# A hybrid decoder step on one core: the shift rows move to another buffer, and Y0's evacuation to VectorE

**Profile.** The page is one execution under the profiler, slowest core; times in us unless marked ns, Lnnn a source line. Parts: engine busy times, 40 slices in busy tenths (PEclk is TensorE's granted clock), DMA queues, the critical chain, the costliest instruction groups (busy, mean ns, idle before and its releaser), DMA issues.

```text
span 1422.4 us, 18110 instructions
## 1 busy us (share of the span) xinstructions
PE 1318.1 (93%) x6813; PEld 615.4 (43%) x6813; DVE 389.2 (27%) x736; ACT 256.0 (18%) x466; POOL 73.5 (5%) x44
## 2 busy tenths in 40 slices
PE   6999969898888999999999999999999999999995
PEld 5887846797734333333333223323223232233231
DVE  2043775964543111111111111111121111111113
ACT  2112433122102111111111111111111111111112
POOL 0000151450000000000000000000000000000000
PEclk9999988899896999999999999999999999999998
DMA  7446672013463999999999999999999999999994
GB/s 258 165 125 165 219 220 58 15 31 121 182 252 119 372 419 418 419 416 416 418 419 418 418 417 417 418 419 418 417 416 418 419 418 418 416 418 418 419 418 184
DMA packets 96692, 459.88 MB, mean 323 GB/s; under 512 B 11450, under 2 KB 13828, under 8 KB 63884
## 3 DMA queue, kind: packets, MB, share of 16 engines
q1 hardware_dynamic: 93172, 450.42, 79.1%
q0 software_dynamic: 1888, 5.34, 1.9%
q10 hardware_dynamic: 1600, 3.69, 0.8%
HBM read 454.27 MB, written 5.11 MB: 323 GB/s over the span
## 4 chain that ended last, share of the span: by engine, by line
PE 51%; DMA 21%; SPq 16%; DVE 4%; issue 4%; ACT 2%; POOL 1%; ACTq 0%; DVEq 0%; POOLq 0%
DMA ring<-in_w_gate_up 20%; PE ps L1618 11%; PE ps L1647 9%; SPq L475 9%; PE ps L1242 8%; SPq L478 6%; PE ps L1569 3%; PE ps L1374 3%; PE ps L1596 3%; PE ps L1502 2%; PE ps L1636 1%; PE ps L1217 1%; DVE ring L792 1%; PE ps L1443 1%; PE ps L1576 1%
## 5 line engine op out<-in xcount | busy, mean ns | idle before, releaser
L1618 PE MATMUL ps<-ring,work 128*64 128x512 f32 x2048 | 459.9, 599 | 25.0 <-DMA ring<-in_w_gate_up 25.0
L1618 PEld LDWEIGHTS ps<-ring,work 128*64 128x64 f32 x2048 | 138.8, 137 | 344.8 <-issue 264.2
L1647 PE MATMUL ps<-ring,work 128*64 128x512 f32 x1024 | 226.8, 596 | 0.0
L1155 DVE TENSOR_SCALAR work<-ps 128x512 f32<-128x512 f32 x32 | 22.1, 692 | 470.1 <-PE ps L1618 470.1
L1242 PE MATMUL ps<-work,ring 128*128 128x264 f32 x672 | 150.3, 386 | 0.5 <-DVE work L792 0.5
L1242 PEld LDWEIGHTS ps<-work,ring 128*128 128x128 f32 x672 | 127.8, 190 | 22.1 <-DVE work L792 0.6
L1647 PEld LDWEIGHTS ps<-ring,work 128*64 128x64 f32 x1024 | 70.7, 137 | 153.8 <-issue 127.8
L1175 DVE SCALAR_TENSOR_TENSOR work<-work 128x512 f32<-128x512 f32 x32 | 24.1, 752 | 330.7 <-ACT work L709 330.7
L700 ACT ACTIVATE work<-work 128x512 f32<-128x512 f32 x32 | 20.1, 629 | 477.9 <-DVE work L1155 477.9
L792 DVE TENSOR_TENSOR work<-work 128x512 f32<-128x512 f32 (+8 forms) x78 | 62.7, 804 | 48.4 <-ACT work L500 45.0
L1569 PE MATMUL ps<-work 128*64 128x512 f32 x264 | 65.7, 619 | 1.3 <-DVE work L1126 1.3
(11 more groups left out here) (246 smaller groups left out, 1003.5 us busy)
## 6 DMA issues: line engine op xcount, KB each, us to landing
ring<-in_w_gate_up SPq DMA_DIRECT2D x256, 1024.0 KB, 20.1
ring<-in_w_down SPq DMA_DIRECT2D x128, 1024.0 KB, 22.1
ring<-in_w_in SPq DMA_DIRECT2D x6, 3072.0 KB, 15.3
ring<-in_w_out SPq DMA_DIRECT2D x1, 4096.0 KB, 14.3
ring<-in_w_in SPq DMA_DIRECT2D x2, 1536.0 KB, 9.1
ring<-in_cache_k SPq DMA_DIRECT2D x16, 192.0 KB, 3.2
ring<-in_cache_v SPq DMA_DIRECT2D x16, 192.0 KB, 4.8
ring<-in_cache_k SPq DMA_DIRECT2D x8, 256.0 KB, 2.7
```

Source lines behind the costliest of these rows:

```text
L1618: last = mm(PS[bnk][g * 64:g * 64 + 64, :], lhs, UNIT[k][:, base + g * 512:base + (g + 1) * 512], start=False, stop=k == KD - 1)
L1647: last = mm(PS[BY][g * 64:g * 64 + 64, :], lhs, UNIT[u][:, w0:w0 + 512], start=False, stop=k == KD - 1)
```

**Timings so far.**

| | us |
|---|---|
| median of 3 runs | 1424.22 (1423.55 to 1425.91) |
| the profiled execution | 1424.22, its span 1422.4 |
| TensorE busy | 1318.1 (93%) |
| VectorE busy | 389.2 (27%) |
| ScalarE busy | 256.0 (18%) |
| GpSimd busy | 73.5 (5%) |

**Reference program.**

```python
h = rmsnorm(x, ln1); proj = h @ w_in                # qkv | rc (1792 columns) | gates
o_a = attend(q, k, v)                               # three dilated patterns, T5 bias
prev = concatenate([shift_prev, rc[:-1]])           # the previous token's rc
xr = rc + (prev - rc) * rwkv_mu
r, kr, vr, xw, xa, xg = split(xr)
decay = exp(-exp(-softplus(-(w0 + tanh(xw) @ w_decay_up)) - 0.5))
a = sigmoid(a0 + xa @ w_a_up); g = sigmoid(xg) @ w_g_up
wkv_T, y = rwkv_scan(...)                           # delta-rule state over the tokens
o_b = (groupnorm(y) + bonus) * g
x = x + (sigmoid(gate_a) * (o_a @ w_branch_a) + sigmoid(gate_b) * (o_b @ w_branch_b)) @ w_out
x = x + moe(rmsnorm(x, ln2))                        # top 4 of 32 experts
# also returned: k, v, wkv_T, and the last rc row of each request (prompt_shift, sample_shift)
```

**Patch.** Three edits. `shn` moves from the bytes of e[0] in WORK to those of `scanY` in RING; so ScalarE's wait for `st_sh` ahead of the decays goes, the clears of scanX and scanY move behind the copies into `shn`, the first being the instruction that signals `shn`, and VectorE waits for `st_sh` ahead of the clear of `scanY`, after which `scan_zero` is given. In GpSimd's queue the wait for `bias_rows` and the two B3 loads come ahead of the wait for `shn` and the two shift stores. And Y0 is emptied by VectorE, just ahead of Rp, instead of by ScalarE; the sum of the sample's y moves ahead of both, the clears of STd and STe and `diagonals(0)` behind them.

```diff
+        shn = view(RING, 15360, RC)
         scanY = view(RING, 15360, 4 * NCH, 2 * CH)
-        shn = view(WORK, 20744, RC)
...
-            act.wait_ge(S_("st_sh"), 32)
             A_.ready(nc.scalar.activation(r3(e[0]), cur, ACT.Exp, scale=-DECAY), "decays", 1)
...
-            act.wait_ge(S_("st_sv"), 32)
-            for g, (m, pr) in enumerate(GRP):
-                q = slice(pr * 64, pr * 64 + 64)
-                evacuate(f"Y0{m}{pr}", Y0[q, :, m * 128:m * 128 + 128], psum(f"Y0{m}{pr}", 4, 128)[q])
...
             pool.dma_start(bvec_d, bc(bvec[:H], 1, 128)).then_inc(S_("st_bv"), 16)
+            pool.wait_ge(S_("st_bv"), 16)
+            pool.dma_start(B3[:, :, 128:384], ...).then_inc(S_("ld_B3"), 16)
+            pool.dma_start(B3[:, :, 0:128], ...).then_inc(S_("ld_B3"), 16)
+
             pool.wait_ge(S_("shn"), 1)
             pool.dma_start(O["pshift"][0], shn[0:1, :]).then_inc(S_("st_sh"), 16)
             pool.dma_start(O["sshift"][0], shn[1:9, :]).then_inc(S_("st_sh"), 16)
-
-            pool.wait_ge(S_("st_bv"), 16)
-            pool.dma_start(B3[:, :, 128:384], ...).then_inc(S_("ld_B3"), 16)
-            pool.dma_start(B3[:, :, 0:128], ...).then_inc(S_("ld_B3"), 16)
...
             V.ready(v.memset(mcount, 0.0), "kv_zero", 1)
-            V(v.memset(scanX[:, :, 0:CH], 0.0))
-            V.ready(v.memset(scanY[:, :, 0:CH], 0.0), "scan_zero", 1)
...
-            V.ready(v.memset(mcount, 0.0), "shn", 1)
+            V.ready(v.memset(scanX[:, :, 0:CH], 0.0), "shn", 1)
+            dve.wait_ge(S_("st_sh"), 32)
+            V(v.memset(scanY[:, :, 0:CH], 0.0))
+            V.ready(v.memset(mcount, 0.0), "scan_zero", 1)
...
             dve.wait_ge(S_("st_out"), 16 * 6)
+            dve.wait_ge(S_("st_sh"), 32)
...
             V(v.memset(TT[64:128, :, :, 0:64], 0.0))
+            sample_sum("y", 1)
+            dve.wait_ge(S_("st_sv"), 32)
+            for kind in ("Y0", "Rp"):
+                for g, (m, pr) in enumerate(GRP):
+                    job = f"{kind}{m}{pr}"
+                    take(dve, job)
+                    q = slice(pr * 64, pr * 64 + 64)
+                    tok = slice(m * 128, m * 128 + 128)
+                    if kind == "Y0":
+                        V.free(v.tensor_copy(Y0[q, :, tok], psum(job, 4, 128)[q]), job)
+                    else:
+                        V.free(tt(Rp[q, :, tok], psum(job, 4, 128)[q], e[0][q, :, tok], ALU.add), job)
             V.ready(v.memset(STd, 0.0), "std_zero", 1)
             V.ready(v.memset(STe, 0.0), "std_zero", 2)
...
-            diagonals(0)
-            sample_sum("y", 1)
-            dve.wait_ge(S_("st_sv"), 32)
-            for g, (m, pr) in enumerate(GRP):
-                job = f"Rp{m}{pr}"
-                take(dve, job)
-                q = slice(pr * 64, pr * 64 + 64)
-                tok = slice(m * 128, m * 128 + 128)
-                V.free(tt(Rp[q, :, tok], psum(job, 4, 128)[q], e[0][q, :, tok], ALU.add), job)
...
+            diagonals(0)
             for job in STATE_JOBS:
...
-            after(dve, *[f"Y0{m}{pr}" for m, pr in GRP])
             V(v.tensor_copy(YT[:, :, 0:CH], Y0[:, :, 0:CH]))
```

More of the change, by code:

```diff
@@ L733, in _ @@
             pool.dma_start(bvec_d, bc(bvec[:H], 1, 128)).then_inc(S_("st_bv"), 16)
+            pool.wait_ge(S_("st_bv"), 16)
+            pool.dma_start(B3[:, :, 128:384], bass.AP(bvec_d.tensor, 127, [[NREL - 1, 128], [128 * NREL, H], [1, 256]])).then_inc(S_("ld_B3"), 16)
+            pool.dma_start(B3[:, :, 0:128], bass.AP(bvec_d.tensor, 255, [[NREL - 1, 128], [128 * NREL, H], [1, 128]])).then_inc(S_("ld_B3"), 16)
             pool.wait_ge(S_("shn"), 1)
@@ L736, in _ @@
             pool.dma_start(O["sshift"][0], shn[1:9, :]).then_inc(S_("st_sh"), 16)
-            pool.wait_ge(S_("st_bv"), 16)
-            pool.dma_start(B3[:, :, 128:384], bass.AP(bvec_d.tensor, 127, [[NREL - 1, 128], [128 * NREL, H], [1, 256]])).then_inc(S_("ld_B3"), 16)
-            pool.dma_start(B3[:, :, 0:128], bass.AP(bvec_d.tensor, 255, [[NREL - 1, 128], [128 * NREL, H], [1, 128]])).then_inc(S_("ld_B3"), 16)
             for b in range(NB):
```

**Forecast.** TensorE's projection queue was taken to bound the front part, whose delays reach the end undiminished through the DMA-bound experts. 23.9 + 0.9 + 2.0 = 26.8 us on 1424.2 gave 1451.0 us, range 1443 to 1455.

**Outcome.** New time over old: 1.0172, so slower.

The changed kernel takes 1448.12 us (median of 4 executions, 1447.64 to 1448.87); the kernel before, run on the same chip beside it, 1423.88 (1421.45 to 1425.91). The ratio is 1.0172, with a 95% interval of 1.0153 to 1.0190: 24.5 us slower, 21.8 to 27.1. The forecast was 1451.0, with 1443 to 1455 as its range. The profiled execution took 1447.65 us around a span of 1445.6; against the profiled execution before (1424.22) that is 23.4 us, where the sum said 26.8.

What follows compares the result with a forecast made beforehand.

Steps and rivals of the forecast that it cites:

- the sum: Whole kernel: 23.9 us at group 1's start, 0.9 for the clock, 2.0 in the state stage, 26.8 us slower.
- The removed wait: ScalarE ahead of the decays: dropping its wait gains nothing, since the stores landed by 123.5 and the decays start at 145.89.
- The stores' landing: GpSimd's queue: stores issued at 125.2 and 125.8 behind the B3 loads, landing at 136.2.
- Rival (a): GpSimd's queue: stores land at 128.2 to 133.2 without queueing behind B3; 1443 to 1448 us; chance 0.14.
- Rival (b): GpSimd's queue: stores take 33.9 us as the sample store did, landing at 159.7; 1474.5 us; chance 0.04.
- Rival (c): Ahead of lw0: early bias_rows lets stores land by about 108.5, so not slower; 1424 to 1426 us; chance 0.03.
- 3 us smaller: GpSimd's queue: by the prompt store's 7.4 us landing alone, the total loss would be 3 us less.
- The chain from the store to group 1: VectorE 1.3 us, ScalarE's first pair, lg products 3.56: group 1 starts at 141.95 instead of 118.05, +23.9 us.
- The lower clock in group 1: TensorE after its stand: lower clock for 6.9 us from 138.4 reaches group 1; +0.9 us, bounds 0 and 1.7.
- The third edit: State stage: clears and diagonals behind Rp delay st1, so ma0 starts 2.0 us later, bounds 0 and 3.
- The four lg products are as slow again: TensorE ahead of group 1: the lg products take 3.56 us as before, at the lower clock.
- the first term: Start of group 1 on TensorE: 141.95 against 118.05, +23.9 us.

Runs made afterwards that it cites:

- stores_on_act: Changed kernel with both shift stores issued by ScalarE on its own DMA queue instead of GpSimd: 1424.27 us against 1422.40, ratio 1.0015.
- pool_order_only: Kernel before with only GpSimd's new order, the shift stores behind the B3 loads: 1422.45 us against 1422.40, ratio 1.0000.
- y0_clears_first: Kernel before with Y0 emptied by VectorE, but clears, diagonals and sum of y left ahead of it: 1423.81 us against 1423.15, ratio 1.0007.
- no_gap: Kernel before with the shift rows' transposes moved behind group 0, into TensorE's wait: 1418.31 us against 1422.40, ratio 0.9966.
- y0_only: Kernel before with only Y0's evacuation moved to VectorE as in the change: 1423.24 us against 1423.15, ratio 0.9999.
- shift_only: Changed kernel with Y0's move undone, leaving the shift rows' buffer and GpSimd's order: 1446.8 us against 1423.15, ratio 1.0161.
- before_again: Kernel before, unchanged, executed once more for its profile: 1422.63 us against 1421.18 beside it.
- stores_first: Changed kernel with the two shift stores back ahead of the wait for bias_rows: 1438.37 us against 1423.15, ratio 1.0103.

**Why the prediction came out as it did.**

The wait went where the text had put it; several sizes were off, one term was missing, and the total was 2.9 us too high (1451.0 against 1448.12). One reading of the old trace, the prompt store's landing, was wrong and did not enter the sum.

**The removed wait.** Worth nothing, as said. In stores_on_act, where ScalarE has lost it and the store no longer stops anything, no gain shows; in pool_order_only it is kept, with the stores issued at 126.7 and 127.3, and costs nothing either. The decays start at 168.97 in the changed kernel, 23.1 us later, where 24.8 was said.

**The stores' landing.** Issued at 124.39 and 124.91 (said: 125.2 and 125.8), since `bias_rows` took 35.3 us and not 36.2. What was drawn from the old trace, that the sample store lands 0.4 us behind the large transfer ahead of it in its queue, was met: 134.7 against 134.3. The load itself took 10.8 us, not 11.5. So the landing came at 134.7 instead of 136.2. Rival (a) would have had it at 128.2 to 133.2; the main evidence for it, the prompt store's 7.4 us, was a misreading, as the next paragraph tells. Rival (b)'s 159.7 did not come: the 33 us are behind `bias_rows` only. Rival (c)'s condition, a landing by 108.5, was made true by hand in stores_on_act (106.1), by another queue and not by an early `bias_rows`, and the time came out at 1424.27, in its 1424 to 1426.

The rule in the Trainium skill, "DMA: Bandwidth & Descriptors" (Why a DMA increments its semaphore by 16 and not by 1), is that a GpSimd-issued DMA is signalled by all 16 engines, each after its earlier writes. The trace agrees with it, for both stores. The prediction held the prompt store's 7.4 us against it, and that reading was wrong: both stores count on `st_sh`, and the 7.4 us end at the sixteenth of the 32 increments of the two together. In the kernel before sixteen came from 94.6 to 96.5 and sixteen from 121.1 to 123.5, and of the prompt row's own sixteen packets eight began at 93.6 to 95.5 and eight at 120.5 to 122.7, as `bias_rows` ended. So neither that row nor the 6.4 us in the changed kernel shows a quick landing, and the "3 us smaller" had no ground. The sample store landed 0.4 to 1.0 us behind the large transfer ahead of it in its queue in ten of the twelve profiles that have it in GpSimd's queue (1.9 in y0_clears_first; 2.3 in no_gap, issued at 110.70 and landed at 124.7, with `bias_rows` in at 122.4).

**The chain from the store to group 1.** VectorE 1.4 us, ScalarE 0.8, lg products 3.69 (said: 1.3, 0.8, 3.56). Group 1 started at 140.64, against 118.05: 22.6 us later where 23.9 was said, of which 1.5 is the landing.

**The lower clock in group 1.** The granted clock was 0.50, the lower of the two levels (1.2 GHz), from 110.9 to 141.6: it had fallen right behind the 1.5 us wait, as in the first profile of the kernel before, and stayed low over the 22 us in which TensorE stood. Only the last microsecond of it fell on group 1, which took 21.81 us against 21.36: 0.45 us, half of the 0.9 taken and inside the bounds of 0 and 1.7.

**The third edit.** Delay of ma0 after AV: 2.0 us said, 2.0 in the trace against the first profile, with the releaser named as said. That this is also what the end gets was a step too far: alone, in y0_only, it is −0.1 us, give or take 1.6; between shift_only and the changed kernel it is 1.3, and with stores_on_act it is 2.1 (0.4 to 3.8). Its worth at the end was not settled.

**What was given back.** No term of the sum. Group 1's end carried 23.1 us; GpSimd's first product 22.7, AV 21.9; with the third edit's 2.0 ma0 carried 23.9, yt 23.7 and the end of the span 23.2. So 1.2 us went between group 1 and AV and 0.7 behind ma0. Attention, from GpSimd's first product to AV, took 137.9 us instead of 138.8, and lies between 137.5 and 140.5 in the profiles of all these kernels: its own scatter, not an effect that was found.

**The steps that missed** are sizes. Against the profiled execution the sum was 3.6 us too high (26.8 against 23.2 of the span): 1.3 in the landing and the chain behind it, 0.4 in the clock over group 1, 1.9 in what was given back. "The four lg products are as slow again" came true, but the row it was read from is of the exception: in the usual profile of the kernel before they run at the full clock (before_again). In shift_only and stores_first, where the clock fell only while TensorE stood, the eight instructions of the lg products took 3.89 us as well, so here the standing alone is enough. A sum made against before_again (span 1420.8) would have needed 24.8 us, not 23.2. The assumption that one profile stands for the kernel was worth 3.3 us at this place, more than any term's own error, and the text did not question it. Part of the nearness of 26.8 to the measured 24.5 is luck: set against before_again, where group 1 starts at 114.87, the same 141.95 would have given some 27 us for the first term (an estimate from these two figures) where the text had 23.9.

**What to carry to other kernels.**

Moving a buffer moves the wait for its slowest reader to whoever next writes the new place: before doing so, read from the trace when that reader's transfer lands and what the next writer releases, since here 14.7 us at group 1 came from the move although no queue had changed. Ask too what lies ahead of that transfer in its queue; a 56 KB store waited for everything ahead of it, and another queue took back all of the loss at group 1. Where two transfers count on one semaphore, the landing that a profile gives for the first is only where the shared count was half full: go by the packets, or by the landing of the last one. And an idle microsecond on the engine that sets the pace is worth filling with work that nobody awaits, as no_gap shows.

**What the runs showed of the hardware that was not expected.**

- A wait of 1.5 us on TensorE was followed by a granted clock of 0.51 in one profile of the kernel before and of 1.00 in the other; it fell right behind that wait in 2 of 12 profiles (at 111.1, and at 110.9 in the changed kernel), and cost 3.3 us in the first.
- `bias_rows`, 1532 KB read from 8 partitions, took 35.3 to 36.9 us in every profile, some 43 GB/s. In the kernel before eight of its sixteen increments came by 96.2 and eight at 120.9 to 123.1, as if half of the DMA engines carried it. A 56 KB store behind it in its queue took some 18 us longer than from ScalarE's queue.
- TensorE stops in the midst of its small TZ products for 1.2 to 4.6 us with no releaser in the trace. The stop is 4.4 to 4.6 us when a load is issued just ahead of them, and 1.2 to 1.7 when it is held back. It comes behind 165 of them in all thirteen profiles, each time 0.8 to 1.4 us behind the end of a 16 KB packet on the "instruction" queue; that TensorE waits for that packet is not shown.
